# Expert results weighted and summed by an accumulating transfer, with x2 fetched beside the last expert

### What does this kernel compute?

```python
def hierarchical_moe(h, ...):            # top-1 of 4 groups, then top-2 of 8 experts in it
    combine = p_group[:, None] * jax.nn.softmax(top_val, axis=-1)
    ...                                  # tokens sorted by expert, padded into blocks
    def expert_block(args):
        xb, e = args
        return (jax.nn.silu(xb @ w_gate[e]) * (xb @ w_up[e])) @ w_down[e]
    ys = lax.map(expert_block, (xs, block_e)).reshape(n_slots, d)
    out = jnp.zeros((n, d), t.dtype).at[slot_tok].add(ys * slot_w[:, None])

x = x + gate2[:, None, :] * hierarchical_moe(h, ...)
return rms_norm(x, norm_f_g)
```

### What does the change do?

Dispatch now also makes, for each slot of a block, the row of a table of weights in DRAM (`code`) and the row of the sum it is added to (`dest`; padding goes to a spare tile). The experts phase gathers each block's 128 weights on GpSimd, VectorE multiplies them in with the gated product, and GpSimd adds the block's result into `sum_rows` by an indirect accumulating transfer, where before ScalarE stored it. GpSimd waits for each such transfer to land before it goes on to its next block. `sum_rows` is zeroed in the attention phase, by 17 stores of 512 KB, and the zero stores at the end of the experts phase are gone. SyncE loads 12 of the 16 tiles of x2 into the weights' buffers as the last block frees them. The final phase reads one tile of sums where it gathered two, without the weighted sum and without rings of buffers.

```diff
 # attention_phase, SyncE, behind the first load_x
+            sp.wait_ge(zero_set, 1)
+            for t in range(TILES + 1):
+                sp.dma_start(sum_dram[t * P:(t + 1) * P, :], zero[:]).then_inc(zero_stored, 16)
 # dispatch_phase, VectorE and SyncE
+            step(dve.memset(none[:], 0.0), "none")
-            step(dve.tensor_copy(token[:], const["rows"][:]))
+            for j in range(2):
+                step(dve.tensor_scalar(token[:, j], const["rows"][:], 2.0, float(j + 1), ALU.mult, ALU.add))
+            step(dve.tensor_scalar(spare[:], const["rows"][:, 0:1], float(SEQ + 1), None, ALU.add))
...
-            step(dve.tensor_copy(tables["rows"][:], slot_rows[:, 0:BLOCKS + 1]))
+            step(dve.tensor_scalar(code_i[:], slot_rows[:, 0:BLOCKS + 1], -1.0, None, ALU.add))
+            step(dve.tensor_scalar(code_i[:], code_i[:], 1, None, ALU.arith_shift_right))
+            step(dve.tensor_scalar(tables["rows"][:], code_i[:], 0.0, None, ALU.max))
+            step(dve.tensor_copy(tables["code"][:], slot_rows[:, 0:BLOCKS + 1]))
+            step(dve.tensor_scalar(dest_f[:], slot_rows[:, 0:BLOCKS + 1], 0.0, spare[:, 0:1], ALU.is_equal, ALU.mult))
+            step(dve.tensor_tensor(tables["dest"][:], dest_f[:], code_i[:], ALU.add))
+            sp.dma_start(weight_dram[1:, :].rearrange("(t p j) o -> p t (j o)", p=P, j=2), weight[:],
+                         allow_slow_non_contiguous=True).then_inc(weight_stored, 16)
 # experts_phase, SyncE, behind the last block
-            with sp.Fori(0, idle + 1) as n:
-                sp.dma_start(y_dram[ds((BLOCKS - n) * P, P), :]..., zero[:]...).then_inc(zero_stored, 16)
+            for c in GATE + UP + DOWN:
+                sp.wait_ge(low_done[c], o + 1)
+                sp.dma_start(raw[:, c].rearrange("p (t n) -> p t n", n=D),
+                             x2_dram[2 * c * P:2 * (c + 1) * P, :].rearrange("(t p) n -> p t n", p=P)).then_inc(x2_loaded[c], 16)
 # experts_phase, GpSimd
+            def gather_weight(n, u):
+                pool.wait_ge(act_done, n)
+                pool.tensor_copy(code[u][:], column("code", n)).then_inc(code_set, 1)
+                pool.wait_ge(code_set, n + 1)
+                pool.indirect_dma_start(weight[u][:], None, weight_dram,
+                                        bass.IndirectOffsetOnAxis(ap=code[u][:], axis=0)).then_inc(weight_loaded[u], 16)
+            def scatter(n, u):
+                pool.tensor_copy(dest[u][:], column("dest", n)).then_inc(dest_set, 1)
+                pool.wait_ge(dest_set, n + 1)
+                pool.wait_ge(y_done, n + 2)
+                pool.indirect_dma_start(sum_dram, bass.IndirectOffsetOnAxis(ap=dest[u][:], axis=0), y[:, u], None,
+                                        compute_op=ALU.add).then_inc(stored, 16)
+            def scattered(n):
+                pool.wait_ge(stored, 16 * n + 16)
+                pool.sem_inc(y_free, 1)
             def work(n, u, i, first, last):
                 if not last:
                     gather(n + 2, u, i + 1)
+                if not first:
+                    scatter(n - 1, 1 - u)
+                if not last:
+                    gather_weight(n + 2, u)
+                if not first:
+                    scattered(n - 1)
 # experts_phase, ScalarE and VectorE
-                act.wait_ge(stored[u], 16 * i + 16)
+                act.wait_ge(y_free, n + 1)
                 act.copy(y[:, u], down[:]).then_inc(y_done, 1)
-                act.wait_ge(y_done, n + 2)
-                act.dma_start(y_dram[ds(n * P, P), :], y[:, u]).then_inc(stored[u], 16)
-                dve.tensor_tensor(act_h[:], gated[:], up[:], ALU.mult).then_inc(act_done, 1)
+                dve.wait_ge(weight_loaded[u], 16 * i + 16)
+                dve.scalar_tensor_tensor(act_h[:], gated[:], weight[u][:, 0:1], up[:], ALU.mult, ALU.mult).then_inc(act_done, 1)
 # final_phase (16 tiles; x(t) is in raw for t < 12, in late above)
-                for j, y in enumerate((ya, yb)):
-                    pool.indirect_dma_start(y[t % B][:], None, y_dram, ...).then_inc(y_loaded[t % B], 16)
+                sp.dma_start(moe[:, t], sum_dram[t * P:(t + 1) * P, :]).then_inc(sum_loaded[t], 16)
+                if t >= EARLY:
+                    sp.dma_start(late[:, t - EARLY], x2_dram[t * P:(t + 1) * P, :]).then_inc(late_loaded[t - EARLY], 16)
-                act.mul(ya[t % B][:], ya[t % B][:], weight[:, 0, t:t + 1]).then_inc(first_done, 1)
-                dve.scalar_tensor_tensor(yb[u][:], yb[u][:], weight[:, 1, t:t + 1], ya[u][:], ALU.mult, ALU.add).then_inc(sum_done, 1)
-                dve.tensor_tensor(yb[u][:], yb[u][:], gate2[:], ALU.mult).then_inc(gated_done, 1)
+                dve.tensor_tensor(moe[:, t], moe[:, t], gate2[:], ALU.mult).then_inc(gated_done, 1)
```

More of the change, by code:

```diff
@@ L507, in _, with attention_phase @@
                 means(CHUNKS - 1, g)
-def attention_phase(nc, ins, const, queries, keys, vT, hT_dram, oT_dram, w_loaded):
+def attention_phase(nc, ins, const, queries, keys, vT, hT_dram, oT_dram, sum_dram, w_loaded):
     CHUNK = BANK // P
@@ L544, in attention_phase @@
         o = s.sb("o", [P, 2, BANK])
+        zero, zero_set, zero_stored = s.sb("zero", [P, D]), s.sem("zero_set"), s.sem("zero_stored")
         z = s.ps("z", [P, 4, BANK])
@@ L621, in _ @@
                 sp.wait_ge(o_stored[u], 16 + 8 * CHUNKS * PAIRS)
+            sp.wait_ge(zero_stored, 16 * (TILES + 1))
             for n in range(X_RING):
@@ L857, in _ @@
             dve.memset(vT[:, SEQ:SEQ + 1], 0.0).then_inc(v_pad, 1)
+            dve.memset(zero[:], 0.0).then_inc(zero_set, 1)
             dve.wait_ge(v_pad, 1)
@@ L1421, in _, with dispatch_phase @@
             dve.wait_ge(logits_done, 2 + TILES)
-def dispatch_phase(nc, const, logits, weight, slot, tables):
+def dispatch_phase(nc, const, logits, tables, weight_dram):
     T = TILES
@@ L1447, in dispatch_phase @@
         slot_block, slot_block_f, slot_place = s.sb("slot_block", [P, 2, T], U32), s.sb("slot_block_f", [P, 2, T]), s.sb("slot_place", [P, 2, T])
-        token = s.sb("token", [P, T])
+        weight, slot = s.sb("weight", [P, T, 2]), s.sb("slot", [P, 2, T], U32)
+        token, spare = s.sb("token", [P, 2, T]), s.sb("spare", [P, 1])
+        code_i, dest_f = s.sb("code_i", [P, BLOCKS + 1], I32), s.sb("dest_f", [P, BLOCKS + 1])
+        none = s.sb("none", [P, 1])
         place_hot, block_hot = s.sb("place_hot", [P, 2, T, P]), s.sb("block_hot", [P, 2, T, BLOCKS + 1])
@@ L1453, in dispatch_phase @@
                                                            s.sem("ranked"), s.sem("rows_found"))
+        weight_stored = s.sem("weight_stored")
         at = {}
@@ L1510, in _ @@
             for j in range(2):
-                step(dve.tensor_tensor(weight[:, j], gap[:, j], p_group[:, :, 0], ALU.mult))
+                step(dve.tensor_tensor(weight[:, :, j], gap[:, j], p_group[:, :, 0], ALU.mult), "weighted")
             dve.wait_ge(ranked, 1)
@@ L1534, in _ @@
                                        slot_block_f[:, j].unsqueeze(2).to_broadcast([P, T, BLOCKS + 1]), ALU.is_equal))
-                step(dve.tensor_tensor(block_hot[:, j], block_hot[:, j], token[:].unsqueeze(2).to_broadcast([P, T, BLOCKS + 1]),
+                step(dve.tensor_tensor(block_hot[:, j], block_hot[:, j], token[:, j].unsqueeze(2).to_broadcast([P, T, BLOCKS + 1]),
                                        ALU.mult), f"hot{j}")
@@ L1560, in _ @@
             dve.wait_ge(rows_found, 1)
-            step(dve.tensor_copy(tables["rows"][:], slot_rows[:, 0:BLOCKS + 1]))
+            step(dve.tensor_scalar(code_i[:], slot_rows[:, 0:BLOCKS + 1], -1.0, None, ALU.add))
[4 more added lines that the diff above has]
+            step(dve.tensor_tensor(tables["dest"][:], dest_f[:], code_i[:], ALU.add))
+        @block.sync
+        def _(sp):
+            sp.wait_ge(done, at["none"])
+            sp.dma_start(weight_dram[0:1, :], none[0:1, :]).then_inc(weight_stored, 16)
+            sp.wait_ge(done, at["weighted"])
+            sp.dma_start(weight_dram[1:, :].rearrange("(t p j) o -> p t (j o)", p=P, j=2), weight[:],
+                         allow_slow_non_contiguous=True).then_inc(weight_stored, 16)
+            sp.wait_ge(weight_stored, 32)
         @block.scalar
@@ L1582, in _, with experts_phase @@
             mm.then_inc(rows_found, 1)
-def experts_phase(nc, ins, const, tables, h2_dram, y_dram):
-    ZERO_COLS = 256
+def experts_phase(nc, ins, const, tables, raw, x2_loaded, weight_dram, x2_dram, h2_dram, sum_dram):
     HALF = KD * F // 2
@@ L1601, in experts_phase @@
         s = Scope(nc, stack, "moe")
-        raw = s.sb("raw", [P, PIECES, HALF])
         high, low = s.sb("high", [P, PIECES, HALF], F32R), s.sb("low", [P, PIECES, HALF], F32R)
@@ L1609, in experts_phase @@
         y = s.sb("y", [P, 2, D])
-        zero = s.sb("zero", [P, ZERO_COLS])
         gate, up = s.ps("gate", [P, BANK]), s.ps("up", [P, BANK])
@@ L1615, in experts_phase @@
         row_set = s.sem("row_set")
```

(108 more changed lines are left out.)

### What does the profiler show before the change?

How to read it: one execution, slowest core, us unless ns; L and a number is a source line. 1 busy time by engine, 2 the same in 40 slices (tenths; PEclk the granted TensorE clock), 3 DMA queues, 4 the chain that set the end, 5 groups by cost and what they waited for, 6 DMA issues and landing times. The chain is left out here.

```text
span 2730.3 us, 37852 instructions
## 1 busy us (share of the span) xinstructions
PE 2432.4 (89%) x11754; PEld 1856.1 (68%) x11755; DVE 1610.9 (59%) x1609; ACT 1254.7 (46%) x1783; POOL 471.8 (17%) x475
## 2 busy tenths in 40 slices
PE   4997998998999699999999899669999999999940
PEld 1775466575585378787877688558888888888830
DVE  3454865846738544445443544468667865669839
ACT  2332664745737533333332322127556754557724
POOL 0100202001000053535352111010111111101122
PEclk9998999999999899999999899769999999999975
DMA  7312123031040255555553544248778976679897
GB/s 263 112 70 74 28 63 95 17 91 52 20 118 7 93 158 177 161 177 161 177 162 100 181 155 154 74 185 338 287 284 309 400 294 246 243 285 401 342 360 320
DMA packets 226340, 493.85 MB, mean 181 GB/s; under 512 B 20227, under 2 KB 136963, under 8 KB 200644
## 3 DMA queue, kind: packets, MB, share of 16 engines
q1 hardware_dynamic: 186036, 357.00, 36.7%
q0 software_dynamic: 28832, 103.82, 11.2%
q10 hardware_dynamic: 11376, 31.86, 3.0%
HBM read 408.22 MB, written 84.41 MB: 180 GB/s over the span
## 5 line engine op out<-in xcount | busy, mean ns | idle before, releaser
L1686 DVE TENSOR_TENSOR moe_low<-moe_raw,moe_high 128x2048 fp32r<-128x2048 f32 x192 | 431.1, 2285 | 77.3 <-ACT moe_high L1787 77.3
L1787 ACT CAST moe_high<-moe_raw 128x2048 fp32r<-128x2048 f32 x192 | 357.2, 1910 | 52.1 <-issue 38.2
L880 DVE TENSOR_TENSOR_SCAN att_prod<-att_stay,att_prod,all_causal 128x512 f32<-128x512 f32 x192 | 244.0, 1326 | 45.6 <-ACT att_stay L776 45.5
L995 PE MATMUL mix_gate_ps<-mix_hT_high,mix_wg_high 128*128 128x512 f32 x512 | 200.8, 392 | 33.6 <-DVE mix_hT_low L1105 24.1
L687 PEld LDWEIGHTS att_turned<-all_ident,att_prod 128*128 128x128 f32 x1088 | 118.6, 143 | 132.8 <-DVE att_prod L880 109.5
L997 PE MATMUL mix_gate_ps<-mix_hT_high,mix_wg_low 128*128 128x512 f32 x512 | 199.7, 390 | 0.0
L996 PE MATMUL mix_gate_ps<-mix_hT_low,mix_wg_high 128*128 128x512 f32 x512 | 199.7, 390 | 0.0
L785 ACT COPY att_prodT<-att_turned 128x512 f32<-128x512 f32 (+3 forms) x320 | 154.9, 532 | 86.5 <-PE att_turned L687 85.3
L1134 DVE TENSOR_TENSOR mix_gate<-mix_gate,mix_branch_ps 128x512 f32<-128x512 f32 x64 | 43.9, 687 | 240.0 <-PE mix_branch_ps L997 239.9
L687 PE MATMUL att_turned<-all_ident,att_prod 128*128 128x128 f32 x1088 | 163.7, 288 | 20.4 <-DVE att_prod L880 17.3
L776 ACT ACTIVATE att_stay<-att_z 128x512 f32<-128x512 f32 (+3 forms) x320 | 154.1, 536 | 33.2 <-PE att_z L675 32.4
(11 more groups left out here) (284 smaller groups left out, 5528.3 us busy)
## 6 DMA issues: line engine op xcount, KB each, us to landing
moe_raw<-in_w_exp_gate SPq DMA_DIRECT2D x64, 1024.0 KB, 7.2
moe_raw<-in_w_exp_up SPq DMA_DIRECT2D x64, 1024.0 KB, 8.7
moe_raw<-in_w_exp_down SPq DMA_DIRECT2D x64, 1024.0 KB, 7.7
mix_raw_g<-in_w_in SPq DMA_DIRECT2D x64, 512.0 KB, 4.0
att_x<-hT_rows SPq DMA_DIRECT2D x100, 256.0 KB, 3.3
y_rows<-moe_y ACTq DMA_DIRECT2D x44, 512.0 KB, 8.3
mix_raw_mod<-in_w_ada POOLq DMA_DIRECT2D x32, 512.0 KB, 5.3
y_rows<-moe_zero SPq DMA_DIRECT2D x21, 512.0 KB, 6.7
```

The costliest lines, as they stand in the source:

```text
L880: dve.tensor_tensor_scan(prod[:, n % PROD_RING, h, 0:m * P], stay[:, n % 2, h, 0:m * P], mask, start, ALU.mult, ALU.max).then_inc(prod_don ...
L995: pe.matmul(to, w[0][:, k], x[0][:, k], start=(k == 0), stop=False)
L1686: eng.tensor_tensor(low[:, c], raw[:, c], high[:, c].bitcast(F32), ALU.subtract).then_inc(low_done[c], 1)
L1787: act.copy(high[:, c], raw[:, c]).then_inc(high_done[c], 1)
```

### How long did it take before?

| what | value |
|---|---|
| median of 3 runs (lowest to highest) | 2729.58 us (2728.11 to 2730.26) |
| the profiled execution's own time | 2732.34 us |
| its span | 2730.3 us, mean granted TensorE clock 0.949 |
| busy in the span | TensorE 89%, VectorE 59%, ScalarE 46%, GpSimd 17% |
| stretch 2450 to 2550 us (experts) | TensorE 100.00 of 100 us, VectorE 87.79, DMA share 1.01 at 400 GB/s |
| stretch 2250 to 2350 us (experts) | TensorE 100.00 of 100 us, VectorE 56.89, DMA share 0.58 at 218 GB/s |
| stretch 2650 to 2670 us (final) | TensorE 0, VectorE 19.62 of 20 us, DMA share 1.03 at 414 GB/s |
| store of a block's result, 512 KB | 44 of them, median 8.3 us from issue to landing |
| store of 512 KB of zeros | 21 of them, issued from 2591.4 to 2620.0 us |

### What was predicted before the run?

VectorE was taken to bound the final phase, TensorE to be busy throughout the experts phase. 2729.6 us less 20.5 (weighted sum), less 5 (earlier start), plus 2 (dispatch), plus 8 (stalls) gave 2714 us, range 2703 to 2762.

### Did it help?

Change in run time: +0.38%.

The changed kernel took 2739.47 us (median of 9 runs, 2734.14 to 2747.77) against 2729.58 us before (9 runs, 2725.6 to 2734.66). The ratio is 1.0038, with a 95% interval of 1.0025 to 1.005: slower by about 0.4%. The time lies inside the stated range of 2703 to 2762 us, but on the other side of the kernel before: 2714 us and faster was forecast, and slower had been given a chance of 0.26.

A forecast was written before the change was run, and what follows sets the result against it.

The forecast's parts named there:

- One pass of VectorE less in the final phase: Final phase: the weighted sum goes from VectorE's four passes per tile, 16 times 1.28 us, saving 20.5 us.
- The final phase starts 5 us sooner: Start of the final phase: VectorE's first operation comes near 2643 us and not about 2648.3, 5 us earlier.
- Dispatch 2 us longer: Dispatch: eight short steps in series are added, costing about 2 us.
- Zeroing the sums in the attention phase: Attention phase: zeroing hides beside the work there, with no time added in the forecast.
- GpSimd's chain in the experts phase "just fits": Experts phase: copy, accumulation, index and gather take 23.4 us against about 24; occasional stalls put at 8 us.
- what TensorE leaves: Experts phase: from a down product's end to the turn of the rows three blocks on, about 24 us.
- the strongest way to the slower side: Experts phase: accumulation takes 16 us, not 12, giving 2781 us; slower by over 0.2% in all had chance 0.26.
- copy of the result: Experts phase, first term of GpSimd's chain: copying a block's result takes 1.0 us.
- accumulation until it is seen landed: Experts phase, chain term: the accumulating transfer takes 12 us, a little above a same-size gather's 9.4 us.
- copy of the indices and its semaphore: Experts phase, chain term: the index step before the gather takes 1 us.
- gather of the rows until TensorE turns them: Experts phase, last chain term: gathering the rows for three blocks on takes 9.4 us.
- The rival: Experts phase: with 16 us accumulations, each two-block loop grows 3.4 us; 22 loops cost 75 us; no chance of its own.

### Why was the prediction wrong?

The forecast was 2714 us, faster; measured were 2739.47 us, slower than the 2729.58 us before. Point by point:

- **One pass of VectorE less in the final phase, 20.5 us: right.** From VectorE's first operation there to the end it took 64.5 us after and 87.0 before, 22.5 us less.
- **The final phase starts 5 us sooner: too much.** It was 1.8 us. The forecast took the second tile's weighted sum in the kernel before for the first; the first began at 2643.32 us, not 2648.3. The changed kernel took 17.4 us from the last result's copy to VectorE's first operation, as forecast (18).
- **Dispatch 2 us longer: right,** 2.5 us with the entry into the experts phase. Zeroing the sums in the attention phase left no cost that can be seen.
- **GpSimd's chain in the experts phase "just fits", for 8 us: the step that failed.** The forecast added up the copy of a result, its accumulating transfer and the gather of the next rows behind it to 23.4 us, against 24 us that TensorE leaves. The chain took 27.0 us in a block that came late, and from the first to the last result the experts phase took 35.9 us more than before.

The main cause of the measured outcome: GpSimd waits for each accumulating transfer to land before it gathers the rows for three blocks on, and where weights are being loaded this chain is longer than what TensorE leaves it. In the trace TensorE waited ten times for rows, 24.8 us in all, ran at the lower clock behind six of the waits, and took 809.1 us from first to last result where it had taken 773.2. With that wait moved behind the gather, the add and all its traffic kept, the kernel took 2704.0 us, 35 us less than the change as it was made and 25 us less than the kernel before, and TensorE no longer waited for rows. With the wait kept in place and only the copy of the indices put ahead of it, the kernel took 2705.66 us; with the add taken out of the transfer, which then lands 1.6 us sooner, 2705.76 us; with the small gather of weights taken out, 2739.45 us, no change.

The mechanism was in the forecast, in the sum and as the strongest way to the slower side, where the accumulation takes 16 us and not 12; the sizes were wrong. What TensorE leaves was right: 24 us forecast from the end of a down product, 24.2 us in a block that came late (2015.51 to 2039.71). The chain was forecast at 23.4 us and took 27.0 there:

| term | forecast, us | in that block, us |
|---|---|---|
| copy of the result | 1.0 | 1.02 |
| handover to GpSimd | none | 0.78 |
| accumulation until it is seen landed | 12 | 11.97 |
| copy of the indices and its semaphore | 1 | 1.93 |
| gather of the rows until TensorE turns them | 9.4 | 11.30 |

So the accumulation, the term that the forecast doubted and made its rival of (16 us), was right, and the plain terms around it were short. Two handovers, from ScalarE to GpSimd and from GpSimd's index copy to its gather, took 0.78 us each. Another part goes with VectorE's work: GpSimd's instructions that began beside one of its subtractions (2.29 us each) ended only after it. The index copy took 1.15 us and not 0.18, the issue of the gather 2.87 us; before the change that issue took 0.97 us in some blocks and 2.23 in most, so that the 9.4 us had part of this in them. The 9.4 us for the gather was a median besides, and what counts for a wait is the slow blocks: the longest landing before was 10.5 us.

The price of running over was mis-sized too, in both directions. The rival put an overrun of 3.4 us on each of 22 loops of two blocks, 75 us in all. Measured were nine waits of 2.35 to 3.27 us: in many blocks the chain was far shorter, as an accumulation was seen landed after 6.6 us where the DMA engines were busy for 0.44 of the time, and after 12.0 us where they were for 1.02. But a wait did not always end with itself: behind six of the nine the granted clock read 0.50 (1.2 GHz) over 3 us, and the next block, with no wait, took 19.6 to 19.9 us and not 18.16, 9.9 us in all. With waits of at most 0.64 us, without the add, the granted clock stayed at 1.00 in the stretches of 100 us between 1850 and 2550 us.

The Trainium skill says in SBUF — State Buffer, "Who interferes with whom", that a VectorE instruction with two inputs in SBUF contends with a GpSimd instruction that reads SBUF. By that rule the subtraction (two inputs in SBUF) holds back the index copy and the issue that reads the indices. The trace agrees for the subtraction that runs when GpSimd's instruction begins: the copy ended at 2030.43 us, 0.04 us after VectorE's pair of subtractions, and the issue ended 0.84 us after the end of the subtraction that it had begun beside. The next subtraction, which had already begun, did not hold the issue back.

### What carries over to other kernels?

When a wait for a landing is put on an engine that also issues the next loads, add up the whole chain with the slow case of each term, the handovers included, against what the busy engine leaves: 2.35 to 3.27 us of overrun in nine of 44 blocks, with what followed them, outweighed 24 us saved elsewhere. Put such a wait in front of the operation that needs it (here the next accumulation) and not behind the one that caused it; the order of two lines was worth 35 us here. Near the limit any microsecond off the chain counts: two quite different edits, the copy of the indices put ahead of the wait and the add taken out, brought the late rows from 27.0 to 24.0 us after the result's copy, and the kernel to 2705.7 and 2705.8 us. So look for the cheapest.

### What did the runs show of the hardware?

- Adding in an indirect transfer of 512 KB costs little by itself: 10.5 us to landing against 8.9 plain (medians beside the same weight loads), 1.61 us of GpSimd against 0.99 to issue it.
- An instruction of GpSimd is lengthened by the subtraction of VectorE that runs when it begins. In the changed kernel all 24 issues of the gather of rows that began beside one ended 0.84 or 0.85 us after the end of that subtraction, whether or not the next had begun, and took up to 2.88 us; the other 21 took 0.96 to 1.04 us. With the wait for the landing moved, none began beside a subtraction, and each took 0.96 to 1.05 us.
- After six of nine gaps of TensorE of 2.35 to 3.27 us the granted clock read 0.50 over the next 3 us; after the other three (2.45, 2.64 and 2.80 us) it read 1.00. Gaps of 0.64 us and less left no such mark. What decides between the two is open.
- The same indirect accumulation of 512 KB took from 5.9 to 11.5 us to land; in the two cases looked at, the shorter one went with a DMA share of 0.44 and the longer one with 1.02.
